# A hybrid decoder layer on eight cores: own-token projections moved into the opening, prefix tiles behind them

**Profiler page.** The page is one execution under the profiler, slowest core; times in us unless marked ns, Lnnn a source line. Parts: engine busy times, 40 slices in busy tenths (PEclk is TensorE's granted clock), DMA queues, the critical chain, the costliest instruction groups (busy, mean ns, idle before and its releaser), DMA issues.

```text
span 561.4 us, 8524 instructions; the slowest of 8 cores (555.7 to 561.4 us)
## 1 busy us (share of the span) xinstructions
PE 497.0 (89%) x3254; PEld 455.8 (81%) x3254; DVE 407.2 (73%) x631; ACT 229.4 (41%) x449; POOL 229.1 (41%) x144
## 2 busy tenths in 40 slices
PE   1898999999969968699969894999999999999993
PEld 1775877778749958599858893989999999999993
DVE  1431445535575999999984757799999998888864
ACT  4236544555422613414528342524242443343434
POOL 0001433132552373727951327154445465646502
PEclk9998999999998986778867787799999999999998
DMA  7999999784325241202470243146666776554202
GB/s 216 331 336 325 320 340 330 229 256 148 115 75 171 91 149 41 75 20 57 131 207 0 93 171 112 39 151 215 236 222 230 218 251 197 197 189 151 76 2 75
DMA packets 27419, 95.23 MB, mean 170 GB/s; under 512 B 3297, under 2 KB 4594, under 8 KB 27122
## 3 DMA queue, kind: packets, MB, share of 16 engines
q1 hardware_dynamic: 27378, 94.68, 51.9%
HBM read 93.62 MB, written 1.05 MB: 169 GB/s over the span
## 4 chain that ended last, share of the span: by engine, by line
DVE 38%; PE 28%; issue 15%; DMA 7%; POOL 7%; ACT 3%; SPq 1%; DVEq 0%; POOLq 0%
DVE arena L1226 14%; DVE w_lo L1110 9%; PE ps L496 8%; PE ps L497 8%; PE ps L498 8%; POOL arena L421 4%; DVE arena L1124 3%; DMA x_tok<-in_xp 3%; DVE arena L1443 2%; DMA xt_ch<-in_xt 2%; DMA raw<-in_ada 2%; POOL arena L414 1%; PE ps L528 1%; DVE arena L1224 1%; POOL hx L428 1%
## 5 line engine op out<-in xcount | busy, mean ns | idle before, releaser
L496 PE MATMUL ps<-h_hi,w_hi 128*128 128x258 f32 (+1 forms) x584 | 179.1, 307 | 30.1 <-DVE h_lo L1416 8.2
L405 POOL TENSOR_TENSOR w_lo<-raw,w_hi 128x1024 fp32r<-128x1024 f32 (+1 forms) x49 | 128.1, 2623 | 173.7 <-ACT w_hi L835 173.6
L497 PE MATMUL ps<-h_lo,w_hi 128*128 128x258 f32 (+1 forms) x584 | 175.4, 300 | 0.0
L498 PE MATMUL ps<-h_hi,w_lo 128*128 128x258 f32 (+1 forms) x584 | 175.1, 300 | 0.0
L496 PEld LDWEIGHTS ps<-h_hi,w_hi 128*128 128x128 f32 x584 | 121.3, 208 | 34.2 <-issue 26.4
L497 PEld LDWEIGHTS ps<-h_lo,w_hi 128*128 128x128 f32 x584 | 121.9, 209 | 0.1
L498 PEld LDWEIGHTS ps<-h_hi,w_lo 128*128 128x128 f32 x584 | 121.8, 208 | 0.0
L1110 DVE TENSOR_TENSOR w_lo<-raw,w_hi 128x1024 fp32r<-128x1024 f32 x50 | 104.0, 2116 | 1.6 <-POOL w_hi L400 1.6
L1226 DVE SCALAR_TENSOR_TENSOR arena<-arena,vec 128x258 f32<-128x258 f32 x116 | 82.5, 752 | 1.7
L835 ACT ACTIVATE w_hi<-raw 128x1024 fp32r<-128x1024 f32 (+1 forms) x74 | 73.0, 1024 | 1.1 <-PE ps L568 1.1
L1124 DVE SCALAR_TENSOR_TENSOR arena<-raw,c_row 128x1024 f32<-128x1024 f32 x40 | 55.9, 1398 | 23.2 <-DMA raw<-in_ada 23.2
(11 more groups left out here) (181 smaller groups left out, 630.0 us busy)
## 6 DMA issues: line engine op xcount, KB each, us to landing
raw<-in_ada SPq DMA_DIRECT2D x48, 512.0 KB, 10.8
raw<-in_wup SPq DMA_DIRECT2D x44, 512.0 KB, 5.4
raw<-in_wdown SPq DMA_DIRECT2D x22, 512.0 KB, 4.8
raw<-in_win SPq DMA_DIRECT2D x20, 512.0 KB, 4.0
xt_ch<-in_xt SPq DMA_DIRECT2D x14, 512.0 KB, 12.5
x_tok<-in_xp SPq DMA_DIRECT2D x14, 512.0 KB, 13.4
raw<-in_wout SPq DMA_DIRECT2D x8, 512.0 KB, 5.0
resid<-in_xw SPq DMA_DIRECT2D x1, 1152.0 KB, 20.0
```

The costliest lines, as they stand in the source:

```text
L405: nc.gpsimd.tensor_tensor(lo, r, hi.bitcast(F32), ALU.subtract).then_inc(sem["lo_pool"], 1)
L496: mm(dst, wh, xh, start=start, stop=False)
L497: mm(dst, wh, xl, start=False, stop=False)
L498: return mm(dst, wl, xh, start=False, stop=stop)
```

**Old kernel.**

| what | before |
|---|---|
| time, median of 3 runs | 571.3 us (564.98 to 571.85) |
| the profiled execution: time, span of its slowest core | 563.19 us, 561.4 us |
| busy: TensorE / VectorE / ScalarE / GpSimd | 497.0 / 407.2 / 229.4 / 229.1 us |
| granted TensorE clock, median of cores 0 to 3 / 4 to 7 | 0.952 / 0.912 |
| read from HBM | 93.62 MB |
| chain that ended last: VectorE / TensorE / issue / DMA / GpSimd | 38 / 28 / 15 / 7 / 7 % |

**Computes.**

```python
mod = c_act @ ada_w[l] + ada_b[l]                      # 1024 -> 6 * 1024
sh1, sc1, gt1, sh2, sc2, gt2 = jnp.split(mod, N_MOD, axis=-1)
h = modulate(rms_norm(x, norm1_g[l]), sh1, sc1)
proj = h @ w_in[l]
q, k, v, g_out, a_lr, u = jnp.split(proj, SPLITS, axis=-1)
log_a = jax.nn.log_sigmoid(a_lr @ w_alpha[l] + b_alpha[l]) / GATE_NORMALIZER
o = gla_chunked(q, k, v, log_a)                        # 4 heads, S_t = diag(exp(log_a_t)) S_{t-1} + k_t^T v_t
o = rms_norm(o, gla_norm_g[l]) * jax.nn.silu(g_out)
u_val, u_gate = jnp.split(u, 2, axis=-1)
u = causal_depthwise_conv(u_val * jax.nn.sigmoid(u_gate), conf_dw_w[l], conf_dw_b[l])   # 31 taps, 512 channels
u = jax.nn.silu(group_norm_tokenwise(u, conf_gn_g[l], conf_gn_b[l])) @ conf_pw_w[l] + conf_pw_b[l]
x = x + gt1 * (jnp.concatenate([o, u], axis=-1) @ w_out[l])
h = modulate(rms_norm(x, norm2_g[l]), sh2, sc2)
z_gate, z_val = jnp.split(causal_depthwise_conv(h @ w_up[l], ffn_dw_w[l], ffn_dw_b[l]), 2, axis=-1)
x = x + gt2 * ((jax.nn.silu(z_gate) * z_val) @ w_down[l])
return rms_norm(x, final_g)
```

**Patch.**

- The own tokens are loaded first, and their norm is done in the opening. Eight of their projections (`a`, four `ug` and three `uv` slabs, listed in `WHOLE`) are done there as plain fp32 products, block by block as the modulation of each 128 channels becomes known, into eight PSUM banks. These slabs are not split.
- Then the rest of the own-token inputs but `v`: `uv` 3, `q`, `k`, `g`, keys transposed, scores. Their slabs are split by ScalarE and VectorE alone; GpSimd takes no part.
- Then the 14 prefix tiles. VectorE does up to nine taps and two `mod_tile`s in each; all 124 taps are on VectorE, one group after the other; the groups' norms run in between.
- `v` is projected at the end of the prefix; then first state, chunk products, states. Two of the four pointwise slabs are projected ahead of the attention's outputs, and the output projection starts with the channels of the convolution.
- The shift part of the modulation, formerly a product on TensorE, is done by `mod_tile` too. The prefix's small tiles have memory of their own; PSUM banks are given out by a table (`HOME`) and weight slots by another (`SLOT`).

```diff
+WHOLE = [("a", 0), ("ug", 0), ("uv", 0), ("ug", 1), ("uv", 1), ("ug", 2), ("uv", 2), ("ug", 3)]
+NW = len(WHOLE)
...
+STREAM = []
+for _k in range(KD):
+    STREAM += [("ada", KD + _k), ("ada", _k)] + ([("whole", 2 * _k), ("whole", 2 * _k + 1)] if 2 * _k < NW else [])
+STREAM += SLABS[:2] + [("wk", 0)] + SLABS[2:6] + [("xt", 0), ("x", 0)] + SLABS[6:8] + [("xt", 1), ("x", 1), SLABS[8]]
 _ada = list(range(16, 40))
-for _s in range(2, len(SLABS)):
+for _i in range(2, NPRE):
+    STREAM += [("xt", _i), ("ada", _ada.pop(0)), ("x", _i), ("ada", _ada.pop(0))]
+STREAM += [SLABS[_s] for _s in range(SLAB["v", 0], SLAB["gate", 0])]
...
+TAP_ORDER = [(_g, _k) for _g in range(4) for _k in range(TAPS)]
...
+    elif _n[0] == "pw" or _n[0] == "out" and _n[1] not in (3, 5, 7):
         HI[_s], LO[_s] = "act", "pool"
     else:
...
+        HI[_s], LO[_s] = "act", "dve"
...
+            def block_of(j, k):
+                cols = mixed if WHOLE[j][0] == "a" else whole
+                w = plain[j][:, k * P:(k + 1) * P]
+                return mm(ps[j][:, 0:cols.stop - cols.start], w, hx[:, k, cols], start=(k == 0), stop=(k == KD - 1))
+
+            for k in range(KD):
+                pe.wait_ge(sem["h_masked"], k + 1)
+                for j in range(min(2 * k, NW)):
+                    ins = block_of(j, k)
+                    if k == KD - 1:
+                        ins.then_inc(sem["whole_done"], 1)
+                for j in range(2 * k, min(2 * k + 2, NW)):
+                    pe.wait_ge(*arrived(("whole", j)))
+                    for before in range(k + 1):
+                        block_of(j, before)
+
+            pe.wait_ge(sem["h_lo"], KD)
+            project(("uv", 3), whole, range(KD), halves)
...
+            for name in (("q", 0), ("q", 1), ("k", 0), ("k", 1), ("g", 0)):
+                project(name, mixed, range(KD), halves)
...
+            groups = {3: (centred, 0), 4: (variance, 0), 7: (centred, 1), 8: (variance, 1), 10: (centred, 2), 11: (variance, 2),
+                      13: (centred, 3)}
             for n in range(NPRE + 2):
                 if n < NPRE:
-                    if n == 0:
-                        pe.wait_ge(sem["c_row_ready"], 2)
                     prefix_ka(n)
-                    if n == 0:
-                        shift_bias(KD - 1).then_inc(sem["bias_done"], 1)
+                elif n == NPRE:
+                    project(("v", 0), mixed, range(KD), halves)
                 else:
...
+                    project(("v", 2), mixed, range(KD), halves)
+                    turn_v(0)
                 if 1 <= n <= NPRE:
                     prefix_decay(n - 1)
-                if n == 5:
-
-                    pe.wait_ge(sem["sqw_sum"], KD - 1)
-                    mm(ps[6][:, 0:W], ones[:, :], hx[:, 0, :], start=True, stop=True).then_inc(sem["msw_done"], 1)
                 if n == NPRE:
-                    pe.wait_ge(sem["kk_done"], NPRE)
-                    project(("uv", 0), whole)
+                    variance(3)
+                    project(("v", 1), mixed, range(KD), halves)
+                if n > NPRE:
+                    project(("v", 3), mixed, range(KD), halves)
+                    turn_v(1)
+
+                    pe.wait_ge(sem["acck"], NPRE + 1)
+                    pe.wait_ge(sem["e_done"], NPRE)
+                    mm(ps[6][:, 0:256], ones[:, :], acck[:, :], start=True, stop=True).then_inc(sem["k1_done"], 1)
                 if n >= 2:
...
+            for k in range(KD):
+                pe.wait_ge(sem["kh_done"], k + 1)
+                for i in range(HEADS):
+                    last = mm(ps[7][:, i * P:(i + 1) * P], kh[:, k, i // 2 * P:(i // 2 + 1) * P],
+                              raw_of(("v", i))[:, k * P:(k + 1) * P], start=(k == 0 and i == 0), stop=(k == KD - 1 and i == HEADS - 1))
+            last.then_inc(sem["s0_done"], 1)
+            chunk_products(0, NCH - 1).then_inc(sem["kv_done"], 1)
+
+            pins = (pin_hi, pin_lo)
+            for i in range(2):
+                project(("pw", i), front, range(4), pins, ready=[("pin_lo", k + 1) for k in range(4)])
...
+            project(("out", 0), front, range(4, 8), halves, ready=p_ready, last=False)
+            for head in range(HEADS):
+                pe.wait_ge(sem["o_sq"], head + 1)
+                over_channels(("oss", head), ones[:, :], o_sq[:, head, :]).then_inc(sem["oss_ready"], 1)
+            for m in (1, 2):
+                project(("out", m), front, range(4, 8), halves, last=False)
+            for m in range(3):
+                project(("out", m), front, range(4), halves, ready=o_ready, first=False)
+            for m in range(3, KD):
+                project(("out", m), front, range(KD), halves)
...
+                mod_tile(KD + k)
+                mod_tile(k)
+                mod_sums(slice(k, k + KD + 1, KD), slice(VEC["ada_b"] + k, VEC["ada_b"] + k + KD + 1, KD), k)
                 dve.wait_ge(sem["mod_sum"], k + 1)
...
+                scaled(scale1[:, k:k + 1], KD + k, 1, v("g1", k), "scale1_ready")
+                if k == 0:
                     dve.wait_ge(sem["rstdw"], 1)
...
+                    for half in (slice(0, 4), slice(4, KD)):
+                        V.tensor_tensor(hx[:, half, :], resid[:, half, :], rstd_b[:, :].unsqueeze(1).broadcast_to([P, KD // 2, W]),
+                                        ALU.mult).then_inc(sem["hx_done"], 1)
+                else:
+                    low_half(k - 1)
+            low_half(KD - 1)
...
+            rest = len(TAP_ORDER) - tap_at[0]
+            for n in range(NPRE + 1):
+                here = min(9, len(TAP_ORDER) - tap_at[0])
+                if n < NPRE:
+                    b = n % 2
+                    dve.wait_ge(sem["a_done"], n + 1)
+                    dve.wait_ge(sem["rstd_pre"], n + 1)
+                    if n == 0:
+                        dve.wait_ge(sem["bias_ready"], 1)
+                    r = stat[:, NPRE + n:NPRE + n + 1]
+                    V.scalar_tensor_tensor(kk[b][:, 0:NKA], ps[4 + b][:, 0:NKA], r, bias[:, :], ALU.mult, ALU.add)\
+                        .then_inc(sem["kk_done"], 1)
+                    dve.wait_ge(sem["kk_done"], n + 1)
+                taps(min(2, here))
+                if n:
+                    keys(n - 1)
+                for _ in range(2):
+                    if left:
+                        mod_tile(left.pop(0))
+                taps(max(0, min(3, here - 2)))
+                if n in (5, 9, 12):
+                    group_scaled({5: 0, 9: 1, 12: 2}[n])
+                if n < NPRE:
+
+                    dve.wait_ge(sem["z_ln"], n + 1)
+                    if n >= 2:
+                        dve.wait_ge(sem["la_sum"], n)
+                    V.scalar_tensor_tensor(la[b][:, :], ps[6][:, 0:256], 0.0, zt[:, :], ALU.min, ALU.subtract).then_inc(sem["la_done"], 1)
+                taps(max(0, here - 5))
+                if n >= NPRE - 3:
+                    through_split(("v", n - NPRE + 3))
```

More of the change, by code:

```diff
@@ new lines @@
+for _s in range(SLAB["gate", 0], len(SLABS)):
+    SLOT[SLABS[_s]] = (2, 3, 5, 4, 0, 1)[(_s - SLAB["gate", 0]) % 6]
+SLOT_FREE = {("q", 1): ("whole_done", 5), ("k", 0): ("whole_done", 6), ("k", 1): ("whole_done", 7), ("g", 0): ("whole_done", 8),
+             ("pw", 0): ("a_done", 13), ("pw", 1): ("a_done", 14), ("out", 2): ("b_done", 13), ("out", 3): ("b_done", 14)}
+for _s, _n in enumerate(SLABS):
+    _old = [_t for _t in range(_s) if SLOT[SLABS[_t]] == SLOT[_n]]
+    if _n not in SLOT_FREE and _old:
+        SLOT_FREE[_n] = ("slab_done", _old[-1] + 1)
@@ L89 @@
+for _s in range(SLAB["gate", 0], len(SLABS)):
     STREAM.append(SLABS[_s])
-    if _s % 2 and 5 <= _s < NPS:
-        STREAM += [("ada", m) for m in _ada[:2]]
-        _ada = _ada[2:]
     if SLABS[_s][0] == "down" and 1 <= SLABS[_s][1] <= 8:
         STREAM.append(("ada", 39 + SLABS[_s][1]))
-RAW = [n for n in STREAM if n[0] not in ("x", "xt")]
+RAW = [n for n in STREAM if n[0] not in ("whole", "wk", "xt", "x")]
 ENTRY = {n: e for e, n in enumerate(RAW)}
-ADA = [n[1] for n in STREAM if n[0] == "ada"]
@@ L233, in view @@
             return v.rearrange("p (a t) -> p a t", **dims) if dims else v
[L235 to L250, removed]
+        wk = arena[:, place["v_tok"]:place["v_tok"] + KD * NKA].rearrange("p (k n) -> p k n", k=KD)
+        shb = arena[:, place["sc"]:place["sc"] + KD * P].rearrange("p (k n) -> p k n", k=KD)
+        junk_first = arena[:, place["u"]:place["u"] + D]
+        junk = arena[:, place["state"]:place["state"] + D]
         c_b = arena[:, place["conv"]:place["conv"] + D].rearrange("p (k n) -> p k n", k=KD)
@@ L506, in project @@
                 s = SLAB[name]
-                xh, xl = xs or (h_hi, h_lo)
-                pe.wait_ge(*lo_done(s))
-                if ROT[name] >= 4:
-                    pe.wait_ge(*free_bank(name))
+                xh, xl = xs
+                if first:
+                    pe.wait_ge(*lo_done(s))
+                    pe.wait_ge(*home_free(name))
```

(262 more changed lines are left out.)

786 lines of the change are left out of this document (255 added, 531 removed).

**Predicted.** VectorE was to pace the prefix tiles, just above TensorE; opening 56, other inputs 40, prefix 136, v projections to scan 44, outputs 50 and feed-forward 211 gave a 537 us span, about 541 us with launch overhead and spread, between 524 and 564 us.

**After the run.** Run time went up by 6.4%.

The changed kernel takes 602.2 us (median of 4, 598.89 to 604.35) against 568.1 us (563.78 to 571.85) for the kernel before: ratio 1.064, 95% interval 1.053 to 1.075. It is slower; the forecast was 541 us and faster.

What follows compares the result with a forecast made beforehand.

Steps and rivals of the forecast that it cites:

- the price of a prefix tile: Prefix stage: VectorE's 7.7 us plus 1 to 2 us sits just above TensorE's 8.9 us; 9.7 us a tile, 136 us for 14.
- an allowance for collisions: Prefix tile: 1 to 2 us added to VectorE's 7.7 us for collisions with GpSimd and waits for its turn.
- The other side, as it was put,: Prefix tiles: VectorE's share, through collisions and its in-order queue, comes to 12 us a tile; prefix 168 us, kernel about 575 us.
- The opening and the other attention inputs: Before the prefix: loads near 14 MB, opening ends at 56 us; other inputs, nine split slabs and decay chain, take 40 us.
- v projections, last states and scan: After the prefix tiles: v projections, last states, first state and scan, all on the path, take 44 us.
- outputs to the feed-forward part: From the attention's outputs to the start of the feed-forward part: 50 us.
- the feed-forward part: Last stage of the kernel: stays at 211 us, as in the kernel before.

**Why the prediction was wrong.**

**The main cause.** The change put the products of the modulation slabs into VectorE's order ahead of the input of the decay, and their loads into the one in-order queue behind loads of `x` that wait for TensorE's states. That closed a loop through a load: states done, `x` issued, slab issued 0.4 us later, landed 4.3 to 6.8 us later, product, taps, decay input, decay, states. It turned at 15.9 us a tile where TensorE's own work is 9.2 us at the full clock. With nothing altered but the places of the slab and `x` in the load order the kernel took 540.8 us in place of 602.2 us, ratio to the kernel before 0.960 (0.953 to 0.966) in place of 1.064; the prefix stage fell from 191.0 to 132.1 us, which is 58.9 us, and the span by 56.8 us.

**The step that failed** is the price of a prefix tile. The prediction set VectorE's work in a tile, with an allowance for collisions, beside TensorE's 8.9 us and took 9.7 us a tile, 136 us for 14. It compared the busy times of engines, never followed when a load may be issued, and so put the latency of a load in each tile at nothing. The stage took 191.0 us: 55 of the 60 us by which the span of 596.9 us missed the 537 us. As a sum of work the step was near: with the two loads exchanged the stage took 132.1 us, VectorE was busy 27.6 of 30 us, and a steady tile took 9.2 us, set by TensorE and not, as forecast, by VectorE.

**The other side, as it was put,** was 12 us a tile through collisions with GpSimd and VectorE's in-order queue, 575 us in all. It named the right stage and the wrong cause. With taps cut to 8 of 258 columns, which halved their time (520 to 248 ns each), a tile still took 14.4 us and the kernel 589.0 us, and in the changed kernel VectorE was busy for about 15 of 30 us, waiting for slabs for 66.5 us of 150. With two loads exchanged and VectorE's work and order untouched, a tile took 9.2 us. VectorE's order did matter in one way: with the decay's input moved ahead of the late slab, a tile took 12.0 us and the kernel 570.2 us.

**The opening and the other attention inputs** were forecast to end at 96 us; the first prefix tile started at 100.0 us. The last fp32 product of the eight projections ended at 58.2 us, forecast 56. In the inputs' stage the same in-order queue shows once: between 55 and 100 us it stood 33.2 us, in four waits, for the projections that free the buffers of `xt` and `x`, and a slab of `g` that stands behind the first `xt` and `x` in the order of loads lay 6.3 us on the chain:

```profile
76.49 6.28 DMA raw<-in_win
82.79 1.06 ACT w_hi L786
```

**The rest** was right within 5 us each: v projections, last states and scan 40.5 us (forecast 44), outputs to the feed-forward part 54.6 us (50), the feed-forward part 210.8 us (211). That the kernel with two loads exchanged took 540.8 us, where 541 was forecast for the change, is in part luck: its stages missed by +5, -4, -4 and +6 us, and these largely cancel.

**The lower clock was a consequence that lengthened the loop.** TensorE waited in each turn and was granted 0.83 of its clock; decay and first half of the states then took 1.22 + 0.85 + 3.30 = 5.4 us in the turn at 212.8 us, at a granted clock of 0.52, and 0.43 + 0.43 + 1.73 = 2.6 us in the kernel with the loads exchanged, at a granted clock of 1.00. As 2.59 / 0.52 is 5.0, I estimate that 2.4 us of the 2.8 us between them are the clock's. The Trainium skill, "TensorE: Matmul & The Clock Gate", section "Part 1: The HAM clock gate", says that the default state is throttled and activity releases the throttle; the traces agree, as the granted clock fell while TensorE waited 4.9 us for `la`, to 0.50 right after the wait, and stood at 1.00 with nothing changed but the order of two loads.

**Why the queue matters.** The issuing queue stood 145.6 us in ten waits for TensorE's states between 120 and 270 us, once for 20.4 us, while the transfers moved 128 GB/s on average, and the slab behind `x` went out only 0.4 us after it. The Trainium skill, "DMA: Bandwidth & Descriptors", section "Anatomy of one DMA — SWDGE (gpsimd) path", states that DMA engines don't wait on semaphores and that any such wait happens on the issuing sequencer before dispatch. The trace agrees: the waits stand in the row of the issuing queue.

**What to carry to other kernels.**

Busy times side by side give a floor for a stage, not its time: before taking that floor, list the loads of the stage in the order of issue, with what each waits for, and look whether a load that waits for late work stands ahead of one that early work needs. If the late work depends on the early work, a load's latency is in every turn. Loads that wait for nothing belong ahead of those that wait for a buffer, by at least one turn of the stage; when a stage shows every engine and the DMA partly idle, follow one turn of the chain of waits and add it up.

**What the runs showed of the hardware that was not expected.**

- A 512 KB load issued 0.4 us behind another of the same size, with two more close behind it, landed 4.3 to 6.8 us after its issue, in a stage that moved only about 140 GB/s on average.
- The same eight records of the states took 1.73 us where the granted clock was 1.00 (2.4 GHz) and 3.41 us where it was 0.50 (1.2 GHz).
- A tap took 0.40 us in the stretch of the kernel before that the prediction read, where 21 follow each other, and mostly 0.50 us on the chain of the changed kernel's prefix tiles. The means over all taps went the other way: 752 ns before, with GpSimd's splits beside many of them, and 520 ns after. That GpSimd's splits are the cause of the 752 ns was not tried; beside the stretch at 0.40 us a split ran too, and it took 7.4 us where the mean of all splits of its size was 2.7 us.
